# A chunked delta-rule recurrence whose 64x64 products move from two quarters of TensorE's array to all four

**Profile.** The page is one execution under the profiler, slowest core; times in us unless marked ns, Lnnn a source line. Parts: engine busy times, 40 slices in busy tenths (PEclk is TensorE's granted clock), DMA queues, the critical chain, the costliest instruction groups (busy, mean ns, idle before and its releaser), DMA issues.

```text
span 4275.4 us, 61501 instructions
## 1 busy us (share of the span) xinstructions
PE 4029.0 (94%) x26288; PEld 2361.5 (55%) x26288; DVE 1502.0 (35%) x3883; ACT 790.6 (18%) x1892; POOL 149.1 (3%) x212
## 2 busy tenths in 40 slices
PE   6999999999889999999898999999999899799997
PEld 2444444544445555774345565656656644358886
DVE  1123333311222232118854544444454421323322
ACT  1212222210212222200012222222222200402211
POOL 0000000000000000000001101101010100000000
PEclk8999999999989999999999999999999899999998
DMA  9233334332323333446650000000000022123332
GB/s 373 101 117 149 148 155 169 149 118 70 111 88 149 153 153 148 187 178 235 246 199 33 32 21 33 32 32 29 25 32 32 2 108 79 40 80 118 109 119 89
DMA packets 72173, 474.49 MB, mean 111 GB/s; under 512 B 7136, under 2 KB 16352, under 8 KB 16608
## 3 DMA queue, kind: packets, MB, share of 16 engines
q1 hardware_dynamic: 55008, 399.90, 24.5%
q0 software_dynamic: 6912, 50.33, 3.1%
q10 hardware_dynamic: 9984, 20.32, 1.3%
HBM read 464.23 MB, written 6.29 MB: 110 GB/s over the span
## 4 chain that ended last, share of the span: by engine, by line
PE 86%; DVE 5%; DMA 5%; ACT 2%; issue 2%; ACTq 0%; DVEq 0%
PE ps L473 54%; PE ps L788 8%; PE ps L522 3%; PE ps L488 3%; DMA ring<-w_in 3%; PE ps L536 2%; DMA X<-w_in 2%; PE ps L529 1%; PE ps L662 1%; DVE PR L1587 1%; PE ps L883 1%; ACT H L1001 1%; PE ps L685 1%; PE ps L813 1%; PE ps L664 1%
## 5 line engine op out<-in xcount | busy, mean ns | idle before, releaser
L473 PE MATMUL ps<-H,ring 128*128 128x512 f32 (+1 forms) x4896 | 1947.7, 538 | 57.0 <-ACT H L1001 30.3
L473 PEld LDWEIGHTS ps<-H,ring 128*128 128x128 f32 x4896 | 895.4, 193 | 726.5 <-issue 601.6
L473 PE MATMUL ps<-Y,ring 128*128 128x256 f32 (+1 forms) x2048 | 665.9, 488 | 0.7 <-issue 0.7
L473 PEld LDWEIGHTS ps<-Y,ring 128*128 128x128 f32 x2048 | 391.4, 191 | 273.3 <-issue 246.5
L1464 DVE SCALAR_TENSOR_TENSOR X<-ps,MOD,X 128x256 f32<-128x256 f32 x96 | 43.5, 481 | 576.9 <-PE ps L473 576.8
L488 PE MATMUL ps<-ring,SC 128*32 128x512 f32 x1152 | 169.9, 669 | 37.9 <-DVE SC L1428 20.9
L788 PEld LDWEIGHTS ps<-X 64*64 64x64 f32 x3584 | 119.6, 134 | 86.1 <-issue 51.2
L1336 DVE TENSOR_REDUCE ST<-ps 128x1 f32<-128x512 f32 (+1 forms) x96 | 57.8, 602 | 265.3 <-PE ps L522 263.4
L788 PE MATMUL ps<-X 64*64 64x64 f32 x3584 | 139.0, 221 | 10.4 <-issue 8.4
L963 ACT COPY PT<-ps 128x512 f32<-128x512 f32 (+1 forms) x128 | 68.2, 533 | 338.1 <-PE ps L529 338.1
L1754 DVE TENSOR_TENSOR QG<-QG,ps 128x512 f32<-128x512 f32 (+1 forms) x80 | 50.7, 634 | 149.6 <-PE ps L788 149.6
(11 more groups left out here) (334 smaller groups left out, 4477.3 us busy)
## 6 DMA issues: line engine op xcount, KB each, us to landing
ring<-w_in SPq DMA_DIRECT2D x381, 1024.0 KB, 4.9
X<-w_in POOLq DMA_DIRECT2D x48, 1024.0 KB, 5.2
X<-ctx_in ACTq DMA_DIRECT2D x2, 2048.0 KB, 29.7
residual_spill<-X ACTq DMA_DIRECT2D x1, 4096.0 KB, 16.6
X<-residual_spill ACTq DMA_DIRECT2D x1, 4096.0 KB, 12.2
X<-x_in ACTq DMA_DIRECT2D x1, 2048.0 KB, 23.9
out<-X ACTq DMA_DIRECT2D x1, 2048.0 KB, 7.9
con<-con_in ACTq DMA_DIRECT2D x1, 1921.0 KB, 8.6
```

The source lines that it names most:

```text
L473: ins = pe.matmul(ps[0:m, bank, 0:w], wt[:, k * P:k * P + m], rhs(k), start=k == 0, stop=k == KT - 1)
```

**Old kernel.**

| what | us |
| --- | --- |
| median of 3 runs (lowest, highest) | 4273.54 (4264.65, 4275.91) |
| the profiled execution's own time | 4276.9 |
| its span in the trace | 4275.4 |
| TensorE busy | 4029.0 (94%) |
| TensorE weight loads (beside the matmuls) | 2361.5 (55%) |
| VectorE busy | 1502.0 (35%) |
| ScalarE busy | 790.6 (18%) |
| GpSimd busy | 149.1 (3%) |
| mean granted clock of TensorE | 0.963 |

**Reference program.**

```python
def wkv7_scan(state, inputs, reverse):
    def step(S, xs):
        r, w, k, v, a, b = xs
        sa = jnp.einsum('bhvk,bhk->bhv', S, a)
        S = S * w[:, :, None, :] + sa[..., None] * b[:, :, None, :] + v[..., None] * k[:, :, None, :]
        return S, jnp.einsum('bhvk,bhk->bhv', S, r)
    ...

def even_mixer(...):
    ...
    for d, reverse in enumerate((False, True)):
        in_c = rwkv_dir_inputs(rc, kc, vc, ..., reverse)
        in_l = rwkv_dir_inputs(rl, kl, vl, ..., reverse)
        s0 = jnp.zeros((B, RWKV_HEADS, RWKV_HEAD, RWKV_HEAD), jnp.float32)
        s_ctx, y_c = wkv7_scan(s0, in_c, reverse)
        _, y_l = wkv7_scan(s_ctx, in_l, reverse)
        ...
    ol = (outs_l[0] + outs_l[1]).astype(hl.dtype)
    yl = (jnp.concatenate([multiscale_pool(al, pool_w, pool_scale), ol], -1) * jax.nn.silu(gl)) @ w_out
```

**Modification.**

`pair` runs a product for both heads: uncrossed, as before, or crossed, where each head's result lands on the other half of the partitions. `each` takes several products and interleaves them chunk by chunk; those that stand together are one crossed and one uncrossed, in two banks. Gram and cross are one phase, as are the first level's two orientations with the transposes. At the last level the products that don't depend on the state (KTK by VTK, MK by VTK, VTK by MK) are made for all four chunks at once, and VectorE adds them later, where TensorE accumulated them in PSUM chunk by chunk. The right side leaves PSUM by an addition of VectorE, where ScalarE copied it. A pair of heads has 65 phases (67 before), and `LAG` is 25 (26).

```diff
-           ([("gram", 0), ("cross", 0), ("tokens", 0)]
+           ([("gram", 0), ("start", 0)]
             + [(x, l) for l in range(1, 6) for x in ("up", "down")]
             + [(x, cc) for cc in range(NCH) for x in ("rhs", "sa", "state")])]
...
-LAG = 26
+LAG = 25
...
-            def each(bank, at, w, lhsT, rhs):
+            def pair(bank, at, w, crossed, lhsT, rhs, **group):
+
+                for r in range(2):
+                    o = slice(*halves[1 - r if crossed else r])
+                    rows = slice(*halves[r])
+                    ins = pe.matmul(ps[o, bank, at:at + w], lhsT[rows], rhs[rows], **group)
+                return ins
+
+            def each(*products):
+
                 for cc in range(NCH):
-                    for h in halves:
-                        ins = pe.matmul(ps[h[0]:h[1], bank, at + cc * w:at + (cc + 1) * w], lhsT(h, cc), rhs(h, cc), start=True, stop=True)
+                    for bank, at, w, crossed, lhsT, rhs in products:
+                        ins = pair(bank, at + cc * w, w, crossed, lhsT(cc), rhs(cc), start=True, stop=True)
                 return ins
...
-                    each(b1, 0, 2 * CH, of(dr.BT), both).then_inc(*up("gram", qs))
-                    claim(b2, "vtk", qs)
-                    each(b2, 0, CH, lambda h, cc: ar(h, cc, 0), of(dr.BT))
-                    each(b2, 256, CH, of(dr.value), lambda h, cc: cn("centre64")[h[0]:h[1], :]).then_inc(*up("gram_flipped", qs))
-                elif name == "cross":
-                    claim(b0, "cross_masked", qs)
-                    each(b0, 0, 2 * CH, of(dr.KTL), both).then_inc(*up("cross", qs))
-                elif name == "tokens":
-                    claim(b1, "ktk", qs)
-                    each(b1, 0, CH, of(dr.BT), eye)
-                    each(b1, 256, CH, of(dr.KTL), eye).then_inc(*up("tokens", qs))
+                    each((b1, 0, 2 * CH, False, of(dr.BT), both), (b0, 0, 2 * CH, True, of(dr.KTL), both)).then_inc(*up("gram", qs))
+                elif name == "start":
+                    claim(b0, "btk", qs)
+                    claim(b1, "btk", qs)
+                    each((b0, 0, CH, False, asks, of(dr.BT)), (b1, 0, CH, True, of(dr.BT), asks))
+                    each((b0, 256, CH, False, of(dr.BT), const("eye64")), (b1, 256, CH, True, of(dr.value), const("centre64"))).then_inc(*up("started", qs))
+                    claim(b2, "ktk", qs)
+                    each((b2, 0, CH, True, of(dr.KTL), const("eye64"))).then_inc(*up("tokens", qs))
                 elif name == "up":
-                    claim(b0, "u_made", ql)
+                    claim(b2, "u_made", ql)
                     pe.wait_ge(*on("xy", level_no(j, s, d, n - 1)))
                     pe.wait_ge(*on("level", 5 * qs + n - 1))
-                    each(b0, 0, CH, at(dr.NT[n - 1]), at(dr.XY[:, 0])).then_inc(*up("ups", ql))
+                    each((b2, 0, CH, True, at(dr.NT[n - 1]), at(dr.XY[:, 0]))).then_inc(*up("ups", ql))
+                elif name == "down" and n < 5:
+                    claim(b0, "xy", level_no(j, s, d, n))
+                    claim(b1, "xy", level_no(j, s, d, n))
+                    pe.wait_ge(*on("u_made", ql))
+                    each((b0, 0, CH, True, at(dr.XY[:, 1]), at(dr.U)), (b1, 0, CH, False, at(dr.U), at(dr.XY[:, 1]))).then_inc(*up("downs", ql))
                 elif name == "down":
...
-                    if n < 5:
-                        each(b2, 0, CH, at(dr.XY[:, 1]), at(dr.U))
-                    each(b2, 256, CH, at(dr.U), at(dr.XY[:, 1])).then_inc(*up("downs", ql))
...
+                    each((b0, 0, CH, False, at(dr.U), at(dr.XY[:, 1])), (b2, 0, CH, True, at(dr.KTK), at(dr.VTK))).then_inc(*up("downs", ql))
+                    claim(b1, "mv_made", qs)
+                    pe.wait_ge(*on("cross_masked", qs))
+                    each((b1, 0, CH, False, at(dr.MK[:, :, 0:CH]), at(dr.VTK)), (b2, 256, CH, True, at(dr.VTK), at(dr.MK[:, :, CH:2 * CH]))).then_inc(*up("begun", qs))
                 elif name == "rhs":
...
-                    for h in halves:
-                        pe.matmul(ps[h[0]:h[1], b1, 0:CH], dr.MK[h[0]:h[1], n, 0:CH], dr.VTK[h[0]:h[1], n, :], start=True, stop=False)
-                        ins = pe.matmul(ps[h[0]:h[1], b1, 0:CH], ar(h, n, 0), dr.S0[h[0]:h[1], n % 2, :], start=False, stop=True)
-                    ins.then_inc(*up("rhs", qc))
+                    pair(b1, 0, CH, True, ar(n, 0), dr.S0[:, n % 2, :], start=True, stop=True).then_inc(*up("rhs", qc))
+                    pair(b0, n * CH, CH, False, dr.S0[:, n % 2, :], ar(n, 1), start=True, stop=False)
                 elif name == "sa":
...
-                    for h in halves:
-                        ins = pe.matmul(ps[h[0]:h[1], b2, 0:CH], dr.XY[h[0]:h[1], 1, n, :], dr.right[h[0]:h[1], :], start=True, stop=True)
-                    ins.then_inc(*up("sas", qc))
+                    pair(b2, 0, CH, True, dr.XY[:, 1, n, :], dr.right, start=True, stop=True).then_inc(*up("sas", qc))
                 elif name == "state":
...
-                    for h in halves:
-                        pe.matmul(ps[h[0]:h[1], b1, 0:CH], dr.KTK[h[0]:h[1], n, :], dr.VTK[h[0]:h[1], n, :], start=True, stop=False)
-                        ins = pe.matmul(ps[h[0]:h[1], b1, 0:CH], dr.BTK[h[0]:h[1], n, :], dr.SA[h[0]:h[1], n, :], start=False, stop=True)
-                    ins.then_inc(*up("states", qc))
...
-                    for h in halves:
-                        o = ps[h[0]:h[1], b0, n * CH:(n + 1) * CH]
-                        pe.matmul(o, dr.S0[h[0]:h[1], n % 2, :], ar(h, n, 1), start=True, stop=False)
-                        pe.matmul(o, dr.VTK[h[0]:h[1], n, :], dr.MK[h[0]:h[1], n, CH:2 * CH], start=False, stop=False)
-                        ins = pe.matmul(o, dr.SA[h[0]:h[1], n, :], dr.MB[h[0]:h[1], n, CH:2 * CH], start=False, stop=True)
-                    ins.then_inc(*up("outs", qc))
+                    pair(b2, 0, CH, False, dr.BTK[:, n, :], dr.SA, start=True, stop=True).then_inc(*up("states", qc))
+                    pair(b0, n * CH, CH, False, dr.SA, dr.MB[:, n, CH:2 * CH], start=False, stop=True).then_inc(*up("outs", qc))
...
-                elif name == "rhs":
-                    act.wait_ge(*on("rhs", qc))
-                    act.copy(dr.right, ps[:, b1, 0:CH]).then_inc(*up("right", qc))
...
-                    dve.tensor_scalar(dr.SP, dr.S0[:, n % 2, :], tail, None, ALU.mult).then_inc(*up("sp", qc))
...
+                    dve.scalar_tensor_tensor(dr.SP, dr.S0[:, n % 2, :], tail, dr.KV[:, n, :], ALU.mult, ALU.add).then_inc(*up("sp", qc))
+                    dve.wait_ge(*on("rhs", qc))
+                    dve.tensor_tensor(dr.right, ps[:, b1, 0:CH], dr.MV[:, n, :], ALU.add).then_inc(*up("right", qc))
```

More of the change, by code:

```diff
@@ L103, in constants @@
         size *= 2
+    add("level0T", two(lv[0].T.astype(np.float32)))
     add("levels", two(np.concatenate([x.astype(np.float32) for x in lv], 1)))
-    add("level0T", two(lv[0].T.astype(np.float32)))
     reset = np.ones((P, TT), np.float32)
@@ L214, in scan_ranks @@
     return {key: n for n, (*_, key) in enumerate(sorted(keys))}
-GRAM, UPS, XYS, CHAIN, ROOTS = (scan_ranks(*names) for names in (("gram",), ("up",), ("gram", "down"), ("rhs",), ("norm", "gnsum")))
+GRAM, UPS, XYS, CHAIN, ROOTS = (scan_ranks(*names) for names in (("gram",), ("up",), ("start", "down"), ("rhs",), ("norm", "gnsum")))
 def scan_phases(slot):
@@ L395, in bass_two_blocks @@
         flat = lambda a: a.rearrange("p s n -> p (s n)")
+        flat4 = lambda a: a.rearrange("p a c n -> p (a c) n")
         chunked = lambda a: a.rearrange("p (c n) -> p c n", n=CH)
@@ L411, in bass_two_blocks @@
             b.NT = [n12[:, 0], n12[:, 1], n34[:, 0], n34[:, 1], n5[:, 0]]
-            b.U = n5[:, 1]
-            b.VTK, b.BTK, b.KTK = tok[:, 0], tok[:, 1], last[:, 0]
-            b.SA, b.YO = last[:, 1], shaped(two, 2, T)
+            b.U = b.KV = n5[:, 1]
+            b.MV = b.NT[0]
+            b.tokens = tok
+            b.BTK, b.VTK, b.KTK = tok[:, 0], tok[:, 1], last[:, 0]
+            b.SA, b.YO = last[:, 1, 0], shaped(two, 2, T)
             b.out = nine
@@ L439, in level_no @@
         def level_no(j, s, d, l):
-            return XYS[j, d, "down", s, l] if l else XYS[j, d, "gram", s, 0]
+            return XYS[j, d, "down", s, l] if l else XYS[j, d, "start", s, 0]
         taken, product, held = [], {}, {}
@@ L828, in scan_phase @@
                 cs = lambda cc: slice((s * NCH + cc) * CH, (s * NCH + cc + 1) * CH)
[L829 to L833, removed]
+                ar = lambda cc, i: dr.AR[:, s * NCH + cc, i, :]
+                asks = lambda cc: ar(cc, 0)
+                both = lambda cc: dr.AR[:, s * NCH + cc, :, :].rearrange("p a n -> p (a n)")
+                of = lambda a: lambda cc: a[:, cs(cc)]
+                const = lambda name: lambda cc: cn(name)
+                at = lambda a: lambda cc: a[:, cc, :]
```

(97 more changed lines are left out.)

**Outcome.** The kernel now needs 2.8% less time.

The changed kernel takes 4151.40 us (median of 4 runs, 4136.71 to 4160.01) against 4269.09 us (4264.33 to 4275.91) for the kernel before: a ratio of 0.9718, 95% interval 0.9697 to 0.9739. The profiled execution has a span of 4135.2 us.

What follows compares the result with a forecast made beforehand. TensorE was taken to set the pace in the recurrence, busy 288 of every 300 us. A gross gain of 210 us, less half of the chunks' 120 us and some 25 us elsewhere, left net 125 us: 4150 us, range 4080 to 4225.

Steps and rivals of the forecast that it cites:

- That four quarters overlap: Recurrence, 64x64 products: the array's columns take different operands at once; four 32-column products cost 147 ns each, full ones 480.
- a limit of 0.029 us a record whatever the quarter: Small products of the recurrence: records start no closer than this in any quarter; 74 us gross, about 4220 us.
- quarters that don't overlap: Recurrence: quarters sharing rows or columns run one after another, extra products cost full turns; 4290 us, slower given 0.03.
- The gross gain of 210 us: Recurrence, per direction and 256 tokens: 136 turns become 80, so 56 turns x 32 x 0.117 us are saved.
- 48 turns: Chunks before the change, per direction and 256 tokens: turns counted if one head's accumulating products follow one another.
- That the rest of the change saves 45 us without the quarters: Recurrence without overlapping quarters: 124 turns against 136, leaving 45 us, which longer VectorE work and a falling clock eat.
- That 85 us come back: Recurrence: half of the chunks' 120 us turns into waiting, some 25 us go elsewhere; net gain 125 us.
- 60 us for waiting in the chain over the chunks: Chain of right side, correction and state: half of the chunks' 120 us gain becomes waiting, as a guess.
- 25 for imperfect packing: Recurrence outside the chunks: some 25 us of the gross gain lost because products pack imperfectly, as a guess.
- The rival with a falling clock: Recurrence: without quarter overlap, longer VectorE chain and clock falling as TensorE waits eat 45 us; 4290 us, slower given 0.03.

**Why the prediction was right, and which of its terms were not.**

**The main cause.** The kernel went from 4269 to 4151 us because crossed and uncrossed 64x64 products run at the same time on all four quarters of TensorE's array, in a stage in which TensorE was busy 94% of the time. Two runs show it. With every product of the changed kernel put back on its own quarter, all else kept, it took 4266.4 us (ratio to before 0.9994, interval 0.9980 to 1.0008): by itself, on two quarters, the rest of the change is worth nothing that could be measured. The four quarters without the rest of the change were not run. With all four quarters in use but the two products of a phase one after the other instead of alternating, it took 4214.9 us. So 115 us hang on the third and fourth quarter, and 63 of them on alternation alone. The other 52 remain without it. The trace shows overlap of this kind at the ends of the groups: the small products of one slot of the doubling levels take 1.54 us on two quarters, 1.20 grouped on four and 1.08 alternating. A chunk of the chain, where crossed and uncrossed products stand together in either order, takes 4.04 us on two quarters and 3.81 on four.

**That four quarters overlap: right.** The forecast took it from a different case, four 32-column products that cost 147 ns each where a full one costs 480, and had nothing on quarters that share columns. After the change 64 small records pass in 1.09 us, where 32 took 1.08. In one phase of 32 records the starts lie 0.015 us apart (0.48 us over 31 distances), and 0.030 before. Two other outcomes had been named: a limit of 0.029 us a record whatever the quarter (4220 us), and quarters that don't overlap (4290 us). Both are excluded by these rows. Even with no overlap the kernel would not have been slower: that case was run and gave 4266 us.

**The gross gain of 210 us: too large.** It counted in turns of 0.117 us, the time of one small product for both heads, and took 136 of them per direction and half of the tokens before and 80 after. TensorE's busy time in the recurrence fell by 161 us (1129.1 to 967.8). Most of the excess of 49 was the chain over the chunks before, put at 48 turns on the ground that one head's accumulating products hold up the other head's. They mostly didn't. With nothing but the heads made to alternate in the kernel before, its time fell by 12 us and TensorE's busy time in the recurrence by 19 (1129.1 to 1110.0), where the count gave 16 x 32 x 0.117 = 60. A state phase went from 0.89 to 0.73 us, by half of the 0.35 counted. So some 41 of the 49 us were never in the kernel (60 - 19).

**That the rest of the change saves 45 us without the quarters (124 of 136 turns): wrong.** With every product on its own quarter it saved 4 us by the medians, and the interval reaches from 9 us faster to 3 slower. This is the same miscount: take from the 136 turns the 41 us, 11 turns, that weren't there, and 125 are left against 124 (an estimate). On two quarters a chunk of both directions does get shorter, from 4.99 to 4.04 us, but the products taken out of it are done at the last level, where a block of 128 records takes 3.88 us. TensorE's work in the recurrence fell by 12 us and its idle time rose by 14. That the trade pays with four quarters, where those products could ride along in quarters that would be empty, is argued and was not run by itself.

**That 85 us come back: about right as a sum, wrong in its parts.** The forecast took back 60 us for waiting in the chain over the chunks and 25 for imperfect packing, as a guess. By the medians the kernel gained 118 us, so 92 of the 210 are missing. In the two profiled executions 31 us are new idle time of TensorE (70.9 to 102.2 us in the recurrence), and 49 are work that the count had removed and that mostly was never there (210 - 161). Against these stand some 10 us that the profiled execution after was shorter outside the recurrence (140 - 130). In the part before it, which the change leaves alone, the mean granted clock was 0.95 in the one and 0.96 in the other. The rest, some 20 us, goes with the clock too, as told below. The waits that were forecast do exist. A chunk of both directions took 4.7 us before by the forecast, which read the first one, and 4.99 in those behind it. It takes 3.81 us now, where 3.0 were counted as work, and in its slot without a dense product TensorE waits for VectorE's new state. Moving the dense work into this slot gained nothing: with the dense parts shared evenly the kernel took 4154.8 us (ratio 0.9727, against 0.9718). TensorE's idle time in the recurrence was 17 us less in its profile than in that of the changed kernel, but its busy time 35 us more, at a mean granted clock of 0.94 against 0.97. The gross gain was put too high and the losses were of another kind; that 4150 came so near to 4151.4 is luck. (ScalarE's 73 of 300 us in the forecast are 72 in its row; nothing hangs on that.)

**The rival with a falling clock: seen, and worth some 20 us.** The profiles don't show it: over the recurrence the mean granted clock is 0.97 before and after, and the profiled run after is the fastest of its four. Over the whole kernel the runs before have 0.964 to 0.969 (19 runs, median 0.965), those after 0.957, 0.958, 0.962 and 0.964, with 4160.0, 4157.7, 4145.1 and 4136.7 us. At 0.964 the kernel before took 4274 to 4279 us, so at the same clock the change is worth some 140 us, and the medians have 118. That the lower clock costs the other 20 is an estimate from these runs; where in the kernel it was lost was seen only in the fastest of them.

**What to carry to other kernels.**

Where TensorE sets the pace with 64x64 products, let the program put a crossed product right behind an uncrossed one, in different banks, and give the operands the halves that this needs: here each such couple cost the time of one. Count such a gain in the rows' distance between starts, and check the count of the old kernel with a reordering of its loops before believing it: here 60 counted microseconds were 12 of time and 19 of TensorE's work. Moving products out of a serial chain gained nothing measurable on two quarters, since they were done elsewhere instead. Compare the granted clocks beside the times: work that gets denser in one place can leave gaps in another, and here the clock fell to half after some of these.

**What was not expected of the hardware.**

TensorE started small products of a free quarter ahead of earlier ones in the program. In the run in which the two products of a phase stood one after the other, the crossed records of one phase start at 2587.22 us, while uncrossed records from before them in the program still start at 2587.39. In the kernel before, the two heads' accumulating products already overlapped in this way:

```profile
2623.78 0.28 PE L890 MATMUL ps<-X,VA 64*64 64x64 f32 x2
...
2623.90 0.27 PE L890 MATMUL ps<-X,VA 64*64 64x64 f32 x1
...
2624.01 0.22 PE L890 MATMUL ps<-X,VA 64*64 64x64 f32 x1
2624.01 0.22 PE L892 MATMUL ps<-X 64*64 64x64 f32 x1
```

The program has lines 890, 891 and 892 for the first head and then for the second. The second head's line 890 starts at 2623.90 us, before the first head's line 892 at 2624.01. This is what made the count of 48 turns too high. How far ahead TensorE reaches wasn't measured.

The two heads of one `pair` write the same PSUM bank, on different partitions, from different row halves of the array. They overlap all the same, as far as their starts show: 0.029 us a record for both heads in the kernel before, where one head's own records follow each other at 0.06 us (0.28 us for the two at 2623.78, of 0.22 us each). The Trainium skill, page "TensorEngine Tiling (Array Packing)", section "Restrictions and Gotchas", says that different row tiles can't access the same PSUM bank simultaneously; the measurement differs, for two tiles that write different partitions of the bank, and decides for this case.

The granted clock falls to half after some of the gaps. Windows of the changed kernel:

```profile
2452.00:2456.00 4.00, 3.86 (x100) 2.36 (x98) 2.10 (x7) 0.90 (x3) 2.50 (x5) 1.00 0.00 0
2456.00:2461.00 5.00, 2.51 (x73) 2.16 (x77) 4.35 (x16) 1.32 (x3) 0.00 (x0) 0.91 0.60 213
2461.00:2469.00 8.00, 8.00 (x33) 2.80 (x28) 1.87 (x4) 0.73 (x1) 0.00 (x0) 0.50 0.00 0
...
2590.00:2600.00 10.00, 7.37 (x187) 5.13 (x187) 7.43 (x25) 2.23 (x5) 3.04 (x5) 1.00 0.30 107
```

TensorE is busy 2.51 of 5 us while VectorE works out the roots of a pair of heads (busy 4.35), and then runs 8 us at 0.50 of full speed, 1.2 GHz, which is about 4 us lost (an estimate: half of 8). The same work at 2590 to 2600 us, with TensorE busy 7.37 of 10 us, leaves the clock at 1.00. The runs of the changed kernel differ in the same sense: 4136.7 us at a mean clock of 0.964, 4160.0 at 0.957. Why one gap is followed by the lower level and the next isn't was not tried.
